# Hybrid attention trunk on eight cores: a written-out opening, fewer score segments, and softmax denominators from a 65th value column

### Which function is being tuned?

```
h  = rms_norm(x, norm_pre)                      # x: 2048 x 1024
z  = h @ w_in + b_in                            # q, k, v, gates of two branches, forget logits, merge gates
ya = sliding_window_attention(qa, ka, va, sinks, rel_bias) * silu(ga)     # window of 2 chunks of 64
# branch B, 8 heads of 64, causal over all 2048 keys:
logits = q @ k.T * dh**-0.5 + c_t - c_s         # c = cumsum(log_sigmoid(fz))
p      = softmax(where(s <= t, logits, -inf))
yb     = (p @ v) * silu(gf)
merged = sigmoid(ma) * (ya @ w_branch_a) + sigmoid(mb) * (yb @ w_branch_b)
out    = x + rms_norm(merged @ w_out, norm_post)
```

### Which lines change?

Opening. The list of steps of the opening is written out by hand (`OPENING`) in place of the generated one, and the steps are finer: `evac` (ACT) and `take` (DVE) of a projection, `split` (high part) and `part_lo` (low part) of a weight panel, `hi` and `lo` of an x tile, and `sum`, `ss`, `root` of a norm are placed one by one. The first four pieces of x are single tiles with buffers of their own (before: the first two, and buffers shared by pairs), weights get five more stage buffers, the first two tiles are cut in halves of the features, and the first projection does its passes over the high weights before the low weights are there. Sums of squares and their roots stay in PSUM banks 4 and 5, and VectorE multiplies by a factor read from PSUM. Lists say which low and high weight parts GpSimd makes.

Attention. The seven key blocks that depend on the core are ordered in sets of 1, 2 and 4 that share an owner, so the scores of branch B go in 7 segments instead of 11, and each register offset serves a set. Values are stored with a 65th column that holds the constant 1/1024. The product with the values takes three matmuls of 65, 64 and 65 columns in place of two of 128 and 64; high and low products add up in one place, and the denominator comes out beside them. The sums of the exponentials (branch B), the copy of the low half by ACT, the addition by DVE and the normalisation by GpSimd are gone; one VectorE multiplication from PSUM makes the normalised rows. The order of the steps within a head is new.

```diff
-PIECES = [[0], [1]] + [[t, t + 1] for t in range(3, NB + 1, 2)] + [[2]]
-FIRST = 3
+PIECES = [[0], [1], [3], [4]] + [[t, t + 1] for t in range(5, NB + 1, 2)] + [[2]]
+FIRST = 4
+HALVED = 2
+LO_FIRST = 3
+SETS = [(9,), (10, 11), (12, 13, 14, 15)]
-SEGS = [(0, 1), (1, 4), (4, 8), (8, 10)] + [(u, u + 1) for u in range(10, 17)]
+SEGS = [(0, 1), (1, 4), (4, 8), (8, 10), (10, 12), (12, 16), (16, 17)]
+OPENING = [
+    ("sq", 0, 0), ("sum", 0, 0), ("ss", 0), ("root", 0), ("split", ("v", 0)), ("part_lo", ("v", 0)), ("norm", 0),
+    ("split", ("v", 1)), ("hi", 0), ("part_lo", ("v", 1)), ("lo", 0), ("sq", 1, 0), ("sum", 1, 0),
+    ("split", ("v", 2)), ("part_lo", ("v", 2)), ("split", ("v", 3)), ("part_lo", ("v", 3)), ("ss", 1),
+    ("job_hi", ("v", 0, 0)), ("root", 1), ("norm", 1), ("job", ("v", 0, 0)), ("split", ("k", 0)),
...
+LOADS = [
+    ("x", 0), ("w", 0), ("w", 3), ("data",), ("w", 1), ("x", 1), ("w", 2), ("x", 2), ("w", 4), ("w", 5), ("w", 6),
+    ("x", 3), ("w", 7), ("x", 4), ("shapes",), ("w", 8), ("w", 10), ("w", 9),
+]
+POOL_LO = [
+    ("gate", 0, 1), ("gate", 1, 0), ("gate", 1, 2), ("k", 1), ("k", 2), ("k", 3), ("q", 0, 0), ("q", 1, 0),
+    ("q", 1, 3), ("v", 0), ("v", 1), ("v", 3), ("va",),
+]
+POOL_HI = [
+    ("gate", 0, 1), ("k", 1), ("k", 2),
+]
...
-    v_st = place("values", [P, NB, H, 2, DH], F16)
+    v_st = place("values", [P, NB, H, V_W], F16)
...
+                    pool.memset(v_st[:, :, :, V_ONE:V_ONE + 1], V_UNIT).then_inc(prepared, 1)
...
-                            ins = act.activation(row[:, cols], row[:, cols], ACT.Exp, bias=neg_max[:, h % 2, i:i + 1],
-                                                 accum_out=total[:, h % 3, i:i + 1])
+                            ins = act.activation(row[:, cols], row[:, cols], ACT.Exp, bias=neg_max[:, h % 2, i:i + 1])
...
                 elif st[0] == "norm":
-                    chain(dve.reciprocal(rms[:, 0:w], rms[:, 0:w]))
+                    chain(dve.reciprocal(factor_bank(p)[:, 0:w], factor_bank(p)[:, 0:w]))
                     for k in range(KT):
-                        dve.scalar_tensor_tensor(out=xs[:, p % 2, k, 0:w], in0=xs[:, p % 2, k, 0:w],
-                                                 scalar=data[:, D_G + k:D_G + k + 1], in1=rms[:, 0:w],
+                        x_k = xs[:, x_buffer(p), k, x_columns(p)]
+                        dve.scalar_tensor_tensor(out=x_k, in0=x_k,
+                                                 scalar=data[:, D_G + k:D_G + k + 1], in1=factor_bank(p)[:, 0:w],
                                                  op0=ALU.mult, op1=ALU.mult).then_inc(normed_h, 1)
...
                 elif st[0] == "y_sum":
                     h = st[1]
-                    dve.wait_ge(exp_done, NG * (h + 1))
-                    for b in range(2):
-                        ins = dve.scalar_tensor_tensor(
-                            out=junk_s[:, 3 + b, :], in0=total[:, h % 3, :], scalar=1.0,
-                            in1=shp[:, Q_SEL + b * NSEG:Q_SEL + (b + 1) * NSEG], op0=ALU.mult, op1=ALU.mult,
-                            accum_out=sums[:, h % 3, b:b + 1])
-                    chain(ins)
-                    wait(dve, y_normed, h - 1)
-                    dve.reciprocal(inv[:, h % 2, :], sums[:, h % 3, :])
-                    dve.wait_ge(low_copied, h + 1)
-                    dve.tensor_tensor(ysum[:, h % 2, :, :], acc[h % 2][:, :, 0, :], ylo[:, :, :], ALU.add
-                                      ).then_inc(y_summed, 1)
+                    j = h // 2
+                    dve.wait_ge(valued, NG * (h + 1))
+                    dve.reciprocal(inv[:, h % 2, 0:2], acc[h % 2][:, 0:2, 1, 0])
+                    chain(dve.reciprocal(inv[:, h % 2, 2:4], sums[:, h % 3, :]))
+                    dve.tensor_tensor(y_nat[:, j % 2, :, h % 2, :], acc[h % 2][:, :, 0, :],
+                                      inv[:, h % 2, :].unsqueeze(2).to_broadcast([P, 4, DH]), ALU.mult
+                                      ).then_inc(y_normed, 1)
...
-                    pe.matmul(acc_bank[h % 2][:, out_at], pt[:, v % RING, 0, r * P:(r + 1) * P],
-                              vals.rearrange("p a n -> p (a n)"), start=first, stop=False)
-                    ins = pe.matmul(acc_bank[h % 2][:, out_lo], pt[:, v % RING, 1, r * P:(r + 1) * P], vals[:, 0, :],
-                                    start=False, stop=last)
+                    p_hi, p_lo = (pt[:, v % RING, part, r * P:(r + 1) * P] for part in range(2))
+                    pe.matmul(acc_bank[h % 2][:, to_hi], p_hi, v_hi, start=first, stop=False)
+                    pe.matmul(acc_bank[h % 2][:, to_lo], p_hi, v_lo, start=False, stop=False)
+                    ins = pe.matmul(acc_bank[h % 2][:, to_hi], p_lo, v_hi, start=False, stop=last)
```

More of the change, by code:

```diff
@@ L146, in __init__ @@
     def __init__(self):
-        self.steps, self.jobs, self.panels, self.turns = [], [], [], []
-        self.ring = {}
+        self.steps, self.jobs = [], []
         add = self.steps.append
         def split(panel):
-            if panel[0] not in ("v", "k", "wout"):
-                self.ring[panel] = len(self.ring)
-            self.panels.append(panel)
             add(("split", panel))
+            add(("part_lo", panel))
         def job(j):
@@ L159, in job, with evac @@
             add(("job", j))
+            evac(j)
+        def evac(j):
             add(("evac", j))
-        def turn(t):
-            self.turns.append(t)
-            add(t)
+            if j[0] in TAKEN:
+                add(("take", j))
+            if j[0] == "q":
+                add(("twice", j))
         own = [("q", br, j) for br in (1, 0) for j in range(PAIRS)] + [("ka",), ("va",)]
@@ L170, in __init__ @@
         own += [("br", d) for d in range(KT)]
-        todo, ahead = list(own), list(own)
+        todo, ahead = [], []
         def split_ahead(n=1):
@@ L186, in own_jobs @@
                 split_ahead()
[L188 to L207, removed]
@@ L233, in __init__ @@
[L233 to L251, removed]
@@ L270, in __init__ @@
-        add(("evac", keys[3]))
-        add(("band",))
-        own_jobs(2 + FILL_FIRST)
+        self.steps += OPENING
+        self.jobs += [st[1] for st in OPENING if st[0] == "job"]
+        todo = [p for p in own if (("va", 2) if p[0] == "va" else p) not in self.jobs]
+        ahead = [p for p in own if ("split", p) not in OPENING]
+        cut = []
         for step in range(H + 1 + max(behind for _, behind, _ in ORDER)):
@@ L285, in __init__ @@
                         elif kind == "evac":
[L286 to L290, removed]
+                            evac(j)
+                        elif kind == "gated" and j[0] == "gate":
+                            add(("gated", j))
+                        elif kind == "split" and ahead:
+                            cut.append(ahead.pop(0))
+                            add(("split", cut[-1]))
+                        elif kind == "part_lo" and cut:
+                            add(("part_lo", cut.pop(0)))
                 elif kind in ("YT", "y", "y_hi", "y_lo"):
@@ L339, in __init__, with of @@
         add(("out", KT - 2))
+        def of(*kinds):
+            return [st[1] for st in self.steps if st[0] in kinds]
+        self.jobs = of("job")
+        assert of("evac") == self.jobs and of("take") == [j for j in self.jobs if j[0] in TAKEN]
+        tiles = [(p, i) for p, t in enumerate(PIECES) for i in range(len(t))]
+        assert [st[1:] for st in self.steps if st[0] == "sq"] == tiles == [st[1:] for st in self.steps if st[0] == "sum"]
+        assert self.steps.index(("job_hi", ("v", 0, 0))) < self.steps.index(("job", ("v", 0, 0)))
+        for kind in ("S", "bias", "exp", "pt", "pt_lo", "PV"):
+            assert [st[1:] for st in self.steps if st[0] == kind] == [(h, g) for h in range(H) for g in range(NG)]
+        by_dve = [("T",) + st[1:] if st[0] == "pt_lo" else ("YT", st[1]) if st[0] == "y" else (("fgT",), ("fgO",))[st[1] - 3]
+                  for st in self.steps if st[0] in ("pt_lo", "y") or st in (("fg", 3), ("fg", 4))]
+        assert by_dve == [st for st in self.steps if st[0] in ("T", "YT", "fgT", "fgO")]
+        assert of("gated") == [j for j in of("job") if j[0] == "gate"]
+        assert of("ss") == of("root") == of("norm") == of("hi") == of("lo") == list(range(len(PIECES)))
+        self.panels = of("split")
+        self.ring = {p: r for r, p in enumerate(p for p in self.panels if p[0] not in ("v", "k", "wout"))}
+        self.turns = [st for st in self.steps if st[0] in ("T", "YT", "fgT", "fgO")]
         self.job_no = {j: n for n, j in enumerate(self.jobs)}
@@ L361, in __init__, with chunk @@
         self.pool_hi = [st[1] for st in self.steps[first:] if st[0] == "split" and st[1][0] in ("gate", "mg")]
+        self.pool_hi = [q for q in self.panels if q in POOL_HI] + self.pool_hi
         self.act_hi = [q for q in self.panels if q not in self.pool_hi]
```

(76 more changed lines are left out.)

352 lines of the change are left out of this document (189 added, 163 removed), and 27 rows, old and new, of the table OPENING.

### What did one profiled run look like?

The page is one execution under the profiler, slowest core; times in us unless marked ns, Lnnn a source line. Parts: engine busy times, 40 slices in busy tenths (PEclk is TensorE's granted clock), DMA queues, the critical chain, the costliest instruction groups (busy, mean ns, idle before and its releaser), DMA issues.

```text
span 418.3 us, 8562 instructions; the slowest of 8 cores (415.2 to 418.3 us)
## 1 busy us (share of the span) xinstructions
PE 372.7 (89%) x3201; PEld 288.7 (69%) x3201; DVE 310.4 (74%) x733; ACT 222.5 (53%) x497; POOL 91.9 (22%) x101
## 2 busy tenths in 40 slices
PE   0079859999999999999999998999998998899994
PEld 0057748855688457884488776988887888786661
DVE  1897898978667936675227477898899897787775
ACT  2455456273735434352225465778886787544633
POOL 0337904050404040042020003212221232100000
PEclk9999969999999999999999999999999999999998
DMA  6668351723131511101030446765545426938102
GB/s 171 214 156 254 114 151 52 203 61 91 62 95 47 152 50 52 48 6 50 0 77 8 148 138 181 235 194 162 165 145 198 154 105 197 308 115 286 54 0 101
DMA packets 31282, 52.30 MB, mean 125 GB/s; under 512 B 1770, under 2 KB 20874, under 8 KB 31242
## 3 DMA queue, kind: packets, MB, share of 16 engines
q1 hardware_dynamic: 31242, 51.76, 39.8%
HBM read 50.47 MB, written 1.28 MB: 124 GB/s over the span
## 4 chain that ended last, share of the span: by engine, by line
PE 79%; DVE 13%; ACT 3%; issue 2%; DMA 2%; SPq 0%; DVEq 0%; ACTq 0%
PE bank L1344 36%; PE bank L1337 21%; PE bank L1317 5%; PE bank L1427 4%; PE bank L1442 4%; PE bank L1380 3%; DVE x_stage L1128 3%; DMA w_stage<-w_v 2%; PE bank L1405 2%; DVE probs_t L1227 2%; DVE w_ring L1120 1%; DVE square_sums L1112 1%; PE bank L1303 1%; PE bank L1341 1%; PE bank L1407 1%
## 5 line engine op out<-in xcount | busy, mean ns | idle before, releaser
L1344 PE MATMUL bank<-h_own,w_ring 128*128 128x256 f16 (+1 forms) x792 | 93.0, 274 | 1.0 <-issue 1.0
L1344 PEld LDWEIGHTS bank<-h_own,w_ring 128*128 128x128 f16 x792 | 76.8, 98 | 12.5 <-issue 1.2
L1337 PE MATMUL bank<-wv,h_chunks 128*128 128x260 f16 x672 | 77.6, 277 | 0.0
L1344 PE MATMUL bank<-h_chunks,wk 128*128 128x512 f16 (+1 forms) x384 | 74.1, 353 | 0.0
L1337 PEld LDWEIGHTS bank<-wv,h_chunks 128*128 128x128 f16 x672 | 66.2, 99 | 10.7 <-issue 0.5
L1120 DVE SCALAR_TENSOR_TENSOR w_ring<-w_stage,w_ring 128x1024 f16<-128x1024 f32 x42 | 54.8, 1304 | 9.3 <-ACT w_ring L953 6.4
L1344 PEld LDWEIGHTS bank<-h_chunks,wk 128*128 128x128 f16 x384 | 37.4, 98 | 34.1
L1056 DVE SCALAR_TENSOR_TENSOR keys<-bank,bias,keys 64x512 f16<-64x512 f32 (+1 forms) x40 | 25.7, 643 | 30.7 <-ACT keys L892 30.1
L892 ACT ACTIVATE keys<-bank,bias 64x512 f16<-64x512 f32 (+1 forms) x40 | 23.8, 596 | 43.4 <-PE bank L1344 43.1
L819 POOL TENSOR_SCALAR w_ring<-w_stage 128x1024 f16<-128x1024 f32 x19 | 20.9, 1102 | 97.9 <-PE bank L1344 97.9
L1128 DVE SCALAR_TENSOR_TENSOR x_stage<-x_stage,data,rms 128x256 f32<-128x256 f32 (+1 forms) x80 | 39.4, 563 | 0.4
(11 more groups left out here) (152 smaller groups left out, 614.6 us busy)
## 6 DMA issues: line engine op xcount, KB each, us to landing
w_stage<-w_p SPq DMA_DIRECT2D x46, 512.0 KB, 3.9
x_stage<-x_tiles SPq DMA_DIRECT2D x17, 512.0 KB, 5.6
c_row<-forget_c SPq DMA_DIRECT2D x8, 576.0 KB, 5.1
w_out_stage<-w_p SPq DMA_DIRECT2D x8, 512.0 KB, 6.5
c_row<-forget_c SPq DMA_DIRECT2D x8, 448.0 KB, 4.3
w_stage<-w_v SPq DMA_DIRECT2D x4, 520.0 KB, 9.2
x_own<-x_own SPq DMA_DIRECT2D x1, 1024.0 KB, 12.5
out<-result_rows SPq DMA_DIRECT2D x4, 256.0 KB, 2.2
```

What stands on the lines that cost most here:

```text
L1337: ins = pe.matmul(dst[:, 0:2 * VP], h_of(c, a)[:, k, t * P:(t + 1) * P], wv16[:, b, k, 2 * g * VP:2 * (g + 1) * VP], **flags)
L1344: ins = pe.matmul(dst[:, 0:n_cols], w[a][:, k, :], h_of(c, b)[:, k, 0:n_cols], **flags)
```

### How long did it take before?

| | before |
|---|---|
| timed runs, median (lowest to highest) | 431.52 us (421.67 to 443.05) |
| profiled execution, time | 420.07 us |
| profiled execution, span of the slowest core | 418.3 us |
| PE busy, matmuls | 372.7 us (89%), 3201 |
| DVE busy | 310.4 us (74%), 733 instructions |
| ACT busy | 222.5 us (53%), 497 instructions |
| POOL busy | 91.9 us (22%), 101 instructions |
| chain that ended last | PE 79%, DVE 13%, ACT 3%, issue 2%, DMA 2% |

### Faster or slower?

New time over old: 0.9745, so faster.

The changed kernel took 435.91 us as the median of ten runs (408.88 to 439.83), the kernel before 437.29 us (420.8 to 481.31). Six of the ten executions of each kernel took 431 us or more, in the recorded ones with a lower granted clock on one die or both (0.92 to 0.93 of full speed in the profiled execution after, beside 0.99 to 1.00 on the other die), and the comparisons use the other four of each, called runs at full clock. In these the changed kernel took 408.88 to 411.49 us and the kernel before 420.8 to 421.67: ratio 0.9745, 95% interval 0.9711 to 0.9778. In a later set of runs the ratio was 0.9729 (0.9704 to 0.9754). The change is worth about 11 us, 2.6%.

The account below looks back on a forecast made before the run. TensorE was taken to set the end nearly everywhere. 418.3 - 11 (opening) - 4 (attention) + 1 (value product) gave about 404 us of span; 2 us to run time and a spread allowance made 408 us, 8 in 10 between 398 and 422.

Parts of the forecast that it names:

- the opening's 11 us: Opening: TensorE starting some 6 us sooner, plus about 5 us of the later hole and its low clock, together 11 us.
- the subtraction: Whole kernel: 418.3 - 11 - 4 + 1 gives about 404 us of span, then 408 us; faster by over 2% at 0.84.
- VectorE's work is hardly less, so the hole will not vanish: Opening, 50 to 60 us: TensorE stands 5.85 us with VectorE busy 9.77 us; only part of this idle time goes.
- The first projection starts some 6 us sooner: Opening: low parts on GpSimd, second tile's sum later and high parts first start TensorE some 6 us before the old 22.01 us.
- Single tiles, own buffers and the written order take 5 us of the hole: Opening: these three take about 5 us of TensorE's later hole, at 50 to 60 us, and its low clock.
- Three matmuls of 194 columns cost the same as two of 192: Value product: time goes by columns even at 64, so a unit stays at 0.09 us; at worst 1 us over 168 units.
- The rival of 0.18 us a unit: Value product: short matmuls take 0.06 us each, adding 15 us over 168 units; with no opening gain 435 us; slower given 0.04.
- The attention gives 4 us, through earlier probabilities and a shorter way to the normalised rows: Attention: perhaps 4 us of TensorE's idle time over all heads come back; unloaded ScalarE and VectorE are not the bound.

### Why was the prediction wrong: the size of the opening, and the place of the gain in both halves?

The forecast was 408 us, between 398 and 422 us, with 11 us gained in the opening and 4 us in the attention. The four runs at full clock took 408.9 to 411.5 us, from 420.8 to 421.7 us before; the median of all ten was 435.9 us, from 437.3 us. **The step that failed is the opening's 11 us:** the first score, where the opening ends, came 4 us sooner and not 11. The attention gave 7 us in place of 4, and the value product cost less than 1 us. That the runs at full clock lie within 4 us of 408 is luck: a term that was 7 us too large stood beside one that was 3 us too small, and most of either gain came another way than the prediction had it.

A second step failed, the subtraction: a gain worked out from a trace of 418 us was set beside a median of 431.5 us, ten us above every run at full clock. So the forecast claimed 5.5%; the change is worth 2.6% (ratio 0.9745, 0.9711 to 0.9778).

**The main cause of the 11 us.** Two parts of the change won 13.5 us and the rest of it gave 2.8 us back. The root factor of the first norm, left in PSUM instead of SBUF and put alone into the kernel before, gave 412.9 us where that took 421.2 us: 8.3 us, in one run. The attention's part alone took 413.2 to 414.4 us: 7.4 us. Together, with the rest of the opening as it was, they gave 406.6 to 407.9 us beside 420.8 us before and 410.1 us for the whole change. The slowest core's times add up to more than the two give together (15.7 against 13.5 us); by the mean of the eight cores' spans they do add up: 7.1 and 7.0 us alone, 14.3 us together.

**"The opening gives 11 us": wrong in size and in cause.** The first score came at 239 us in place of 243 us, 4 us sooner. The prediction credited GpSimd's larger share, the early start on high parts and the written order, and did not mention the factor in PSUM. That factor was the gain: eight multiplications of 256 columns took 7.82 us with both tensors in SBUF while GpSimd worked, and 3.23 us with one of them in PSUM. With this alone the first score came at 235.3 to 237.4 us, sooner than with the whole change. The prediction also took VectorE's busy time for work ("VectorE's work is hardly less, so the hole will not vanish"): 10 us of the 39.4 us that these multiplications took on core 3 were standing, and with the factor in PSUM alone the hole at 50 to 60 us, a wait of 5.85 us for VectorE's sums of squares, was gone, with a wait of 3.22 us left at 44 to 47 us.

**"The first projection starts some 6 us sooner": it did not.** It started at 20.0 to 22.7 us on the first four cores, as before (19.0 to 23.0 us), although the PSUM factor had cut the first tile's multiplications from 4.92 to 2.16 us. The constants landed behind weight panels and VectorE stood 4.2 us for them; the first tile's low part took 3.90 us beside GpSimd instead of 1.21 us; and TensorE had the second tile's sum ahead of the projection. Giving GpSimd the weights' low parts thus freed VectorE of them and made it slower beside them. With the constants' load and TensorE's sum moved, the first projection did start at 15.1 to 16.3 us, but the time fell by only 2 to 3 us.

**"Single tiles, own buffers and the written order take 5 us of the hole": the reverse.** With the two parts already in, the rest of the new opening costs 2.8 us. In the first 80 us TensorE stands 27.6 us with the whole change (mean of the cores), 22.7 us with the two parts and the old opening. On core 3 one hole is of 3.6 us at 40 to 50 us, where TensorE waits for key weights while GpSimd, 6.6 us late through a small load queued behind a blocked one, makes them; another of 3.0 us lies at 60 to 80 us. Moving that small load, the constants' load and TensorE's second sum gave 2.3 us back (407.5 to 408.8 us), so what is left of the cost, 0.5 us, is within the spread of the runs, 1.3 us in either kernel. How the 2.3 us divide over the three places, and what GpSimd's larger share alone costs, was not isolated.

**"Three matmuls of 194 columns cost the same as two of 192": right.** A unit took 0.09 us in both, and the denominators alone left the time at 420.6 to 421.7 us. They added 0.8 us to TensorE's busy time in the attention (116.1 to 116.9 us), inside the 1 us allowed. The rival of 0.18 us a unit is refuted.

**"The attention gives 4 us, through earlier probabilities and a shorter way to the normalised rows": the idle time was the right place, the size and the cause were off.** The stretch from the first score to the first branch product fell from 125.7 to 118.9 us. The shorter way to the normalised rows gave nothing (126.2 us), although it took 10 us of ScalarE's busy time out of that stretch. The fewer segments gave 3.1 us, half of it TensorE's own time over 64 score matmuls fewer, which the prediction had put at zero since the columns stay. The new order of the steps gave 4.2 us: the transposes had waited seven times, 4.1 us in all, for VectorE's low parts of the probabilities, and with the new order they waited once, 0.4 us. In another execution of the whole change the stretch was 120.0 to 121.8 us, on core 3 with 2.5 us of wait at its start, where it was 118.7 to 119.2 us in the first, so some of this gain can be lost at the end of the opening.

### What carries over to other kernels?

Look at the same instruction with and without GpSimd beside it, minimum against maximum, before giving GpSimd more work: here a VectorE instruction with two SBUF tensors stood up to 2.4 us beside GpSimd, its busy time counted that as work, and leaving one operand in PSUM, where a matmul had put it anyway, freed it. Work taken from an engine that is not waited for gave nothing by itself (10 us of ScalarE's time, 0 us of the total); the order in which a waited-for engine does its steps gave more in the attention than any removal. When a bundle is credited by one sum, put each part alone into the old kernel: here two parts gave 7.4 and 8.3 us and the remainder cost 2.8. And set a gain beside times taken at the same clock as the trace that it was read from.

### What did the runs show of the hardware?

VectorE and GpSimd stand in each other's way, and only for some operands. Ranges of single durations on core 3 (minimum, median and maximum in ns): the multiplication of x by the factor, both in SBUF, in the kernel before, then with the factor in PSUM:

```profile
L1128 DVE SCALAR_TENSOR_TENSOR x_stage<-x_stage,data,rms x80: 339/480/2346, 14.5 to 190.6; 128x256 f32<-128x256 f32 x56, 128x128 f32<-128x128 f32 x24
```
```profile
L1128 DVE SCALAR_TENSOR_TENSOR x_stage<-x_stage,data,bank x80: 340/475/483, 12.9 to 182.6; 128x256 f32<-128x256 f32 x56, 128x128 f32<-128x128 f32 x24
```

The minimum is the same, the maximum falls from 2346 to 483 ns. The difference, 1.9 us, is near the length of one GpSimd instruction (2.1 to 2.2 us each for the weights). In the changed kernel the low part of a weight panel, which reads two SBUF tensors, shows the same range:

```profile
L1216 DVE SCALAR_TENSOR_TENSOR w_ring<-w_stage,w_ring x35: 1211/1222/3584, 65.4 to 387.1; 128x1024 f16<-128x1024 f32 x35
```

The 3584 ns fell beside a GpSimd subtraction of 4.08 us that had started 1.6 us earlier, and ended 1.1 us after it, about the 1.2 us that this instruction takes undisturbed. The Trainium skill states this in "SBUF — State Buffer", section "SBUF: two separate sides": the port pair that VectorE and GpSimd share is an exclusive lock held for the whole instruction, taken by a VectorE instruction with two SBUF inputs against a GpSimd instruction that reads SBUF. The traces agree: 7.82 us with two SBUF tensors, 3.23 us with one in PSUM, and the 3584 ns that end one undisturbed length after GpSimd's instruction.

Short matmuls with a new weight load each kept a spacing of 0.03 us at 64 and 65 columns, a dozen in a row, so a split of one matmul of 128 columns, 0.06 us, into two of half the columns cost nearly nothing here (0.8 us over the attention, the added columns included); but 64 score matmuls fewer at the same columns took TensorE's busy time in the attention down by 1.5 us (116.9 to 115.4 us).
